# Attention half of a two-layer streaming encoder: another order of the query blocks and other weights in the list planner

## The diff under test

Four things in `plan` and one list:

- The order of the blocks: 1, 2, 0, 4, 6, 7, 8, 10, 9, 12, 11, 14, 15, 13, NB, 3, 5 in place of 1, 0, 3, 5, 7, 4, 6, 10, 12, 9, 11, 13, 14, 15, NB, 8, 2.
- The wishes: `idx` of a block is wished for within 0.14 of a block instead of spread over 0.8; the 24 rounds are spread over 1.5 blocks instead of 0.9; `out_turn`, `y_turn` and `project` are wished for about a block earlier.
- The cost of a threshold update (`bisect`) in the planner is 1145 ns in place of 750. This is a number in the planner; the two POOL operations are the same.
- `urge`: an engine's choice may prefer a job with a smaller wish to one that could start a little earlier (ACT 142, POOL 203, DVE 420 ns for one block of wish; PE and SP none).

The jobs themselves, their number and their operands stay; only their order on the engines differs. Line numbers of the attention are one higher in the changed kernel.

```diff
-    BLOCKS = [1, 0, 3, 5, 7, 4, 6, 10, 12, 9, 11, 13, 14, 15, NB, 8, 2]
+    BLOCKS = [1, 2, 0, 4, 6, 7, 8, 10, 9, 12, 11, 14, 15, 13, NB, 3, 5]
...
-                            wish = spread(j - 2.97, j - 2.17, k, n)
+                            wish = spread(j - 3.112, j - 2.975, k, n)
...
-                            wish = spread(j - 2.0, j - 1.12, i, NIT)
+                            wish = spread(j - 2.156, j - 0.621, i, NIT)
...
-                            job("POOL", "bisect", j, i, 750, wish + 1e-6, ("count", j, i), line=chain(j))
+                            job("POOL", "bisect", j, i, 1145, wish + 1e-6, ("count", j, i), line=chain(j))
...
-                        job("PE", "out_turn", j, kv, 450, j + 1.04 + 0.08 * kv, ("out_copy", j, kv),
+                        job("PE", "out_turn", j, kv, 450, j - 0.236 + 0.08 * kv, ("out_copy", j, kv),
...
+                urge = {"SP": 0, "PE": 0, "ACT": 142, "POOL": 203, "DVE": 420}
...
-                                if pick is None or (start, wish) < pick[:2]:
-                                    pick = (start, wish, kind, name, cost)
-                        if pick and (best is None or pick[0] < best[1][0]):
+                                if pick is None or (start + urge[e] * wish, wish) < pick[:2]:
+                                    pick = (start + urge[e] * wish, wish, kind, name, cost, start)
+                        if pick and (best is None or pick[5] < best[1][5]):
```

More of the change, by code:

```diff
@@ L1266, in plan @@
                     for k, (h, i, c0, wd) in enumerate(max_tiles(j)):
-                        wish = spread(j - 0.99, j - 0.34, k, n)
+                        wish = spread(j - 0.953, j - 1.247, k, n)
                         job("PE", "qk", j, k, 0.44 * wd + 4, wish, ("load_q", j, 0), ("mask", j, 2), *key(h // GRP, c0 + wd))
@@ L1296, in plan @@
                     for h in range(2):
-                        job("PE", "y_turn", j, h, 8.0 * T + 100, j + 1.24 + 0.1 * h, ("y_low", j, 0) if h else ("normalise", j, 1))
+                        job("PE", "y_turn", j, h, 8.0 * T + 100, j + 0.628 + 0.1 * h, ("y_low", j, 0) if h else ("normalise", j, 1))
                         job("ACT", "y_high", j, h, 3.33 * T + 60, j + 1.27 + 0.1 * h, ("y_turn", j, h),
@@ L1301, in plan @@
                     for h in range(2):
-                        job("PE", "project", j, h, 5300, j + 1.46 + 0.16 * h, ("residual", j, 0) if h else ("y_low", j, 1),
+                        job("PE", "project", j, h, 5300, j + 0.36 + 0.16 * h, ("residual", j, 0) if h else ("y_low", j, 1),
                             ("low_half", S_ITEM - 1, 0))
                         job("DVE", "residual", j, h, 720, j + 1.54 + 0.16 * h, ("project", j, h), ("load_x", j, 0))
+                urge = {"SP": 0, "PE": 0, "ACT": 142, "POOL": 203, "DVE": 420}
                 lag = {"SP": 5000, "PE": 250, "ACT": 180, "POOL": 200, "DVE": 120}
@@ L1326, in plan @@
                         break
-                    e, (start, _, kind, name, cost) = best
+                    e, (_, _, kind, name, cost, start) = best
                     at[e, kind] += 1
```

## The computation

```python
def dsa_block(q, qi, w, qpos, k_all, v_all, ki_all, topk):
    sc = jnp.einsum('bthd,bsd->bths', qi, ki_all)
    sc = jnp.einsum('bths,bth->bts', jax.nn.relu(sc), w)
    admissible = (kpos[None, :] // CHUNK) <= (qpos[:, None] // CHUNK)
    vals, idx = lax.top_k(jnp.where(admissible[None], sc, -jnp.inf), topk)
    ...
    logits = jnp.einsum('bthgd,btshd->bthgs', qg, kg) * (HEAD_DIM ** -0.5)
    p = jax.nn.softmax(jnp.where(valid[:, :, None, None, :], logits, -jnp.inf), axis=-1)
    o = jnp.einsum('bthgs,btshd->bthgd', p, vg)
```

## Where the time went without the edit

| what | us |
|---|---|
| median of 3 runs (lowest to highest) | 3911.69 (3910.69 to 3914.83) |
| profiled execution, own time | 3910.01 |
| its span, first to last instruction | 3908.2 |
| PE busy, share of the span | 3560.8, 91% |
| DVE busy | 2635.8, 67% |
| ACT busy | 2330.7, 60% |
| POOL busy | 1031.5, 26% |

### Profiler output for the unedited kernel

One profiled execution on the slowest core, in us unless ns is written; L12 is line 12 of the kernel. 1 busy time (PEld: TensorE's weight loads), 2 busy tenths in 40 slices (PEclk: granted clock), 3 DMA queues, 4 the chain that ended last, 5 costly groups with the idle time before them and its releaser, 6 DMA issues. The chain is left out here.

```text
span 3908.2 us, 57041 instructions
## 1 busy us (share of the span) xinstructions
PE 3560.8 (91%) x17620; PEld 1673.4 (43%) x17620; DVE 2635.8 (67%) x6163; ACT 2330.7 (60%) x4386; POOL 1031.5 (26%) x1742
## 2 busy tenths in 40 slices
PE   5999999995888898899989999999858888989998
PEld 3555555551333333233445555555413333333343
DVE  7777777766776766676346666666667667667662
ACT  5333333336788898887323333333287888988862
POOL 0111111114643433333101111111156434333330
PEclk8999999997998999999999999999979989999999
DMA  5222222224211100000151111111242110100001
GB/s 191 88 81 81 81 81 81 79 75 123 85 42 43 32 23 32 24 22 16 38 211 40 39 38 37 37 38 40 53 124 87 38 37 24 34 25 22 23 18 36
DMA packets 174155, 226.62 MB, mean 58 GB/s; under 512 B 77541, under 2 KB 114149, under 8 KB 172138
## 3 DMA queue, kind: packets, MB, share of 16 engines
q1 hardware_dynamic: 171882, 220.01, 18.3%
q0 software_dynamic: 1408, 3.96, 0.3%
q10 hardware_dynamic: 640, 0.13, 0.0%
HBM read 146.63 MB, written 77.39 MB: 57 GB/s over the span
## 5 line engine op out<-in xcount | busy, mean ns | idle before, releaser
L504 PE MATMUL PJ<-arena,hTh 128*128 128x512 f16 (+2 forms) x2176 | 810.3, 372 | 17.4 <-DVE arena L1039 17.4
L505 PE MATMUL PJ<-arena,hTh 128*128 128x512 f16 (+2 forms) x2176 | 809.4, 372 | 0.0
L1647 ACT ACTIVATE arena<-arena 128x768 bf16<-128x768 f32 (+9 forms) x480 | 649.0, 1353 | 178.1 <-POOL arena L1707 168.1
L507 PE MATMUL PJ<-arena,hTl 128*128 128x512 f16 (+3 forms) x1904 | 704.0, 370 | 0.0
L1553 PE MATMUL PV<-pt,arena 128*65 128x512 f32 x1088 | 575.7, 615 | 52.5 <-ACT pt L1627 50.6
L1704 POOL TENSOR_SCALAR arena<-arena 128x1 f32<-128x1 f32 (+1 forms) x720 | 281.2, 391 | 1051.7 <-ACT arena L1647 1047.3
L1707 POOL TENSOR_SCALAR arena<-arena 128x1 f32<-128x1 f32 (+1 forms) x720 | 457.0, 635 | 75.7
L1627 ACT ACTIVATE pt<-LG 128x512 f32<-128x512 f32 (+2 forms) x612 | 329.3, 553 | 103.4 <-PE LG L1538 98.3
L1800 DVE SCALAR_TENSOR_TENSOR arena<-arena 128x512 f32<-128x512 f32 (+5 forms) x420 | 282.6, 694 | 154.9 <-ACT arena L1618 150.0
L1647 ACT ACTIVATE arena<-sc,arena 128x1024 bf16<-128x1024 f32 (+4 forms) x240 | 326.5, 1360 | 89.8 <-POOL arena L1707 85.1
L1618 ACT ACTIVATE arena<-AX 128x512 f32<-128x512 f32 (+5 forms) x688 | 344.1, 530 | 43.9 <-PE AX L1509 35.2
(11 more groups left out here) (277 smaller groups left out, 6126.9 us busy)
## 6 DMA issues: line engine op xcount, KB each, us to landing
yt<-y_d SPq DMA_DIRECT2D x32, 512.0 KB, 3.6
out<-xr SPq DMA_DIRECT2D x32, 512.0 KB, 2.6
w_stage<-in SPq DMA_DIRECT2D x28, 512.0 KB, 4.1
w_d<-w_stage SPq DMA_DIRECT2D x56, 256.0 KB, 2.3
arena<-w_d SPq DMA_DIRECT2D x14, 1024.0 KB, 11.3
arena<-in SPq DMA_DIRECT2D x36, 256.0 KB, 5.6
x<-in SPq DMA_DIRECT2D x16, 512.0 KB, 4.5
y_d<-ga SPq DMA_DIRECT2D x32, 256.0 KB, 2.0
```

Source lines behind the costliest of these rows:

```text
L504: mm(out, hTh[:, par, c, 0:T], weights(g, c, wh), start=(c == 0), stop=False)
L505: mm(out, hTh[:, par, c, 0:T], weights(g, c, wl), start=False, stop=False)
L507: last = mm(out, hTl[:, par, c, 0:T], weights(g, c, wh), start=False, stop=(c == DC - 1))
L1647: A(signs[p][0:T, 0:W], sc[u % 3][0:T, 0:W], ACT.Sign, scale=-1.0, bias=small[u % 3]["mid"][0:T, :], accum_out=small[u % 3]["cnta"][0:T, : ...
```

## Expected

The prediction took the latency of update rounds between ACT and POOL to bound the steady stretch. Per half -62 - 20 + 8 = -74 us, two halves -148, gave 3764 us; forecast 3704 to 3832 (0.70), 8-in-10 range 3704 to 3865.

## On the chip

The edit saved 3.8% of the run time.

The changed kernel takes 3764.18 us (median of 4 runs, 3762.22 to 3766.43) where the kernel before took 3911.64 on the same chip (4 runs, 3910.69 to 3914.83). The ratio is 0.9624, 95% interval 0.9612 to 0.9637: 147 us less, where 148 had been forecast.

The account below looks back on a forecast made before the run.

Parts of the forecast that it names:

- The bound: In a half's steady stretch, the latency of a round (ACT count, POOL update, next count) sets the pace, not engine work.
- Rounds: Waits for threshold updates between a chain's counts, per half: 126.7 us before, 29 after, some 98 freed.
- covered pairs: Successive counts with four or more activations or another chain's count between; 288 of a half's 345 after the change.
- Steady stretch: Middle of a half, 1100 to 1800 us: 76 us of waits freed, gain 62, between 48 and 76.
- Start: Pipeline fill of a half, 896 to 1100 us: 26 of 33.6 us freed, gain 20, bounds 5 and 28.
- End: From a half's last count to its last residual, 78.5 us before: +8 us for exps and wider maxima, bounds 0 and 13.
- Sum: A half: -62 - 20 + 8 = -74 us; two halves -148, giving 3764 us.
- rival 1: Freed waits return as relus waiting for DVE's accumulates: 53 us a half, giving 3871 us; chance 0.12.
- Rival 2: POOL updates slow down where DVE accumulates are bunched: 63 us a half, 45 felt, giving 3854 us; chance 0.06.
- Rival 3: The end grows as last chains finish late: 85 us added a half, giving 3934 us, PE idle; chance 0.08.
- Rival 4: Nothing changes, since PE set the pace already and ACT's waits were free: 3912 us; chance 0.04.
- the other wishes: Earlier `out_turn`, `project`, `idx`, and `urge`: shift buffers' release, not work; costed within the steady term's bounds.

Follow-up runs that it names:

- e5: One POOL operation more in each threshold update: the kernel before goes to 4068.24 us (+158), the changed one to 3830.98 us (+67).
- e1: The kernel before with only the planner's cost of a threshold update changed, 1145 ns for 750: 3923.0 us, where the kernel before took 3907.26.
- e7: The changed kernel with the mask's scan, comparison and maximum in pieces of at most 512 columns: 3757.78 us, ratio 0.9612 to the kernel before.
- e10: The changed kernel with the indexer's tiles (`idx`) spread over 0.8 of a block again: 3969.40 us.

## Looking back

### Why the prediction was right, and where it was not

**The bound.** That the latency of a round and not an engine's work set the pace before is borne out by e5: 83 us more of these waits in a half cost 76. It was not the whole bound: e1 took 49 us of them out of a half, and the half became 7 us longer.

**Rounds: mis-sized.** Freed per half were 68 us (126.7 to 58.3), not 98. The step that was wrong is the one that spread "the other 70.6 of the 126.7 us" over "the 172 pairs with two or three", 0.41 each, and so let these waits go with the pairs and gave covered pairs none. Sorted by what the update's two POOL operations meet on DVE, 15 waits of layer 0's half, 40.6 us, lie beside a wide two-input operation of the mask before, and 17, 37.0 us, after: about one a block, whatever stands between the counts. All others fell from 86.1 to 21.3 us. Pairs that the term called covered hold 18 waits and 20.2 us in the changed kernel. e7 shows the cause by taking the mask's operations apart; the longest wait falls to 2.3 us and 49 us of the program go. So 117 us were left in the program, where "about 60" were forecast.

**Steady stretch: right in the sum, by two errors.** To the last count, start apart, I forecast -62, the middle of 48 and 76. In the middle and the stretch before the last count the waits for updates fell by 50 (81.2 + 11.9 to 30.5 + 12.5), less than the 76 I counted as freed. But 72 to 80 us came off these stretches (89.7 less what the start gave, 17.8 by its waits or 9.6 by its idle time, below), more than I credited. Most of the rest is not waits for another engine. Of the 89.7 us to the last count, ACT's idle time gave 69.3, nearly all of it waits for updates (68.4), and its busy time 20.4. Its busy time in the whole half fell from 840.6 to 825.1 us for the same activations: where one stands right behind another their times overlap by about 0.1 us, as in the earlier trace rows, and more of them do now. Another 4.9 us are exps that moved behind the last count. ACT's 93% in the middle is what I asked for. One slip of the working changed little: 80 less the 5.5 that are left is 74, not 76.

**Start: inside its bounds, its size not measured.** The waits fell from 33.6 to 15.8 us, 17.8 freed, where 26 were counted as freed and 20 taken as time. But ACT's idle time in these 204 us fell by 9.6 only (47.4 to 37.9), for it waited 18.4 us for the indexer's matmuls in place of 13.8. The two windows end at the same time and not at the same job, so what the start alone gave stays open.

**End: mis-sized.** +17.7 for +8, and 96.2 us where 80 to 92 were given. The term counted the exps behind the last count and three projections as before. It overlooked a part of the fourth, block 13's: 11 triples by the counts above, 33 matmuls. They follow each other by 0.21 us, as the timeline of PE at the last count shows:

```profile
1805.97 0.38 PE L1592 MATMUL X<-arena,yTh 128*128 128x512 f16 x1
1806.18 0.38 PE L1593 MATMUL X<-arena,yTh 128*128 128x512 f16 x1
```

That makes 7 us of the 10 that are missing. PE is busy 89.54 of 96 us there, so it is work for the most part and not a wait.

**Sum.** 89.7 - 17.7 = 72.0 a half for 74: start and steady stretch together gave 8 more than forecast (89.7 for 82), and the end lost 10 more. That these two nearly cancel is luck.

**The rivals.** Relus wait for accumulates about 3 us in the half, not 53: rival 1 is out in the changed kernel, though e1 shows the beginning of it (10.8). Rival 2 asked for a mean well over 635 ns; it is 551. But its mechanism is real, one operation further: in the changed kernel it is mostly the mask's wide operations behind which an update waits (37.0 us of waits, against 5.7 beside accumulates). The Trainium skill (SBUF — State Buffer, section "SBUF: two separate sides") says that VectorE and GpSimd hold the shared port exclusively and for a whole instruction; the 3.68 us behind a scan of 4.42 agree, and pieces of 1.22 us made it 0.49. Rival 3: the end did grow, with PE full and not idle as that rival needed. Rival 4 is out.

**What I had costed at nothing.** That the other wishes "only choose among jobs that are ready" was wrong as a reason. Taken back alone they cost 30 (`out_turn` and the rest), 34 (`urge`) and 205 us (`idx`). They were inside the steady term only because its control, the stretches with two chains at 98%, already had everything in place. The forecast took that state as given by the count of covered pairs; e1 and e10 show that pairs may be covered and the gain still not come.

What stays open: why `idx` gathered at one place is worth more than the whole change, and which of the overlapping parts would be the least that does it. Pairs of parts were not tried. Nor is the clock of TensorE set apart: as a mean of its two levels, 1.2 and 2.4 GHz, the granted share was 0.96 in the 700 us of the earlier trace rows and 0.98 in the 600 us of the middle now, and over the whole run it was 0.957 before, 0.966 after and 0.950 in e10; no run tells how much of the time this is.

### What to carry to other kernels

Waits for a short update on another engine may be a bound even where both busy engines stand under 90%; test it by lengthening the update, and see whether the time follows one for one. Removing such waits pays only if something else is ready at that moment: look at which wait takes their place, since one part of a schedule alone (here the cost, or the order of the blocks) can remove waits and lose time. And sum a tail by all the work that now stands behind its last gate, the projections as well as the exps.

### What the hardware did that I had not expected

A POOL operation on one number per partition, 0.30 or 0.38 us alone, took 3.68 and 2.43 us while DVE ran a scan (4.42 us) and a scalar_tensor_tensor (2.35 us), both with two inputs in SBUF. A one-input reduction of 2.35 us in the same stretch delayed nothing. Busy time is no constant of the work either: the same activations are 840.6 us busy in one order and 825.1 in the other, since neighbours overlap.
